# One layer of a hybrid attention and Fourier backbone: where four late modulation chunks and one weight sum stand in the backward stage

## The edit

The four chunks' rows move from behind the second projection half of steps 2, 2, 3 and 4 to ahead of the first half of steps 2, 2, 3 and 3 (the third and fourth step); their outs move to the end of the same steps. The DMA queue issues all four loads in step 1. The sum ("wsum", 1) moves from behind the first projection half of step 1 to ahead of it.

```diff
--- before.py
+++ after.py
@@ -225,27 +225,23 @@
 
     W_LAG, X_LAG = 1, 2
     UP0 = [(m, t) for x, ts in ((0, (2,)), (0, (1,)), (1, (2, 1)), (0, (0,)), (1, (0,))) for t in ts for m in (2 * x, 2 * x + 1)]
-    LATE = {12: 2, 13: 2, 14: 3, 15: 4}
-
-    def late_ada(s):
-
-        out = [("rows", n) for n, at in LATE.items() if at == s]
-        return out + [("out", n) for n, at in LATE.items() if at == s - 1]
+    LATE = {2: (12, 13), 3: (14, 15)}
 
     flow = [("scores", 0)]
     for s in range(NT):
         if s + 1 < NT:
             flow.append(("scores", s + 1))
+        if s == 1:
+            flow.append(("wsum", 1))
+        flow += [("ada", "rows", n) for n in LATE.get(s, ())]
         if s >= W_LAG:
             flow.append(("w", s - W_LAG, 0))
         if s >= X_LAG:
             flow.append(("x", s - X_LAG))
-        if s == 1:
-            flow.append(("wsum", 1))
         flow.append(("o", s))
         if s >= W_LAG:
             flow.append(("w", s - W_LAG, 1))
-        flow += [("ada", what, n) for what, n in late_ada(s)]
+        flow += [("ada", "out", n) for n in LATE.get(s, ())]
         if s < 2:
             flow += [("gate", 2 * s), ("gate", 2 * s + 1)]
         if s in (5, 6):
@@ -744,8 +740,9 @@
 
                 B.take(sp, ("o", s, HK - 1))
                 sp.dma_start(x1[:, j, :], xkeep[P * j:P * j + P, :]).then_inc(s_x1[j], 16)
-                for c in {1: (12, 13), 2: (14,), 3: (15,)}.get(s, ()):
-                    load_chunk(sp, chunk_of[ada2[c]])
+                if s == 1:
+                    for c in range(12, 16):
+                        load_chunk(sp, chunk_of[ada2[c]])
                 if s in (3, 4):
                     load_ff(sp, s - 3, w1_v[:, :, CW * (s - 3):CW * (s - 3) + CW])
 
@@ -1224,6 +1221,8 @@
                         chunk_high(act, len(zin) + c)
                 if s >= W_LAG:
                     squares_w(s - W_LAG, 0)
+                for n in LATE.get(s, ()):
+                    ada_parts(n)
                 if s >= X_LAG:
                     high_2(s - X_LAG)
                 for hp in range(HK):
@@ -1231,9 +1230,6 @@
                     squares(B.take(act, ("o", s, hp))[:, 0:HK * DV], oss[:, c:c + HK], s_oss, DV)
                 if s >= W_LAG:
                     squares_w(s - W_LAG, 1)
-                for what, n in late_ada(s):
-                    if what == "rows":
-                        ada_parts(n)
                 if s < 2:
                     put_gates(2 * s)
                     put_gates(2 * s + 1)
@@ -2240,9 +2236,8 @@
                 if s >= X_LAG:
                     modulate_2(s - X_LAG)
                 gate_o(s)
-                for what, n in late_ada(s):
-                    if what == "out":
-                        mod_cols(ada2[n])
+                for n in LATE.get(s, ()):
+                    mod_cols(ada2[n])
                 if s in (4, 5):
                     chunk_max(dve, F + s - 4)
                 if s == 5:
```

## The computation

```python
ctx_mod = jnp.einsum('d,ldk->lk', jax.nn.silu(c_ctx), w_ada) + b_ada
lat_mod = jnp.einsum('bd,ldk->lbk', jax.nn.silu(c), w_ada) + b_ada[:, None, :]
...
sh_m, sc_m, gt_m, sh_f, sc_f, gt_f = jnp.split(mod.astype(x.dtype), 6, axis=-1)
h = _rmsnorm(x, g_pre_mix) * (1 + sc_m) + sh_m
z = h @ w_in
...
o_f, s_f = _gla_chunked(q, k, v, la_f, s0_fwd)
o_b, s_b = _gla_chunked(flip(q), flip(k), flip(v), flip(la_b), s0_bwd)
o = _rmsnorm(o_f + flip(o_b), g_head).reshape(B, N, V_W) * jax.nn.silu(g)
y_fno = _fourier_mix(u)
y = jnp.concatenate([o, y_fno], axis=-1) @ w_out
x = x + gt_m * _rmsnorm(y, g_post_mix)
h = _rmsnorm(x, g_pre_mlp) * (1 + sc_f) + sh_f
f = jnp.square(jax.nn.relu(h @ w_fc1)) @ w_fc2
x = x + gt_f * _rmsnorm(f, g_post_mlp)
```

## The kernel as it stood

| what | value |
|---|---|
| time, median of 3 runs | 1324.27 us (1312.42 to 1325.47) |
| time of the profiled execution | 1312.15 us |
| span of the profiled execution | 1310.4 us |
| TensorE matmul busy | 1223.2 us (93%) |
| VectorE busy | 676.1 us (52%) |
| ScalarE busy | 417.5 us (32%) |
| GpSimd busy | 212.1 us (16%) |

### Its profile

The page is one execution under the profiler, slowest core; times in us unless marked ns, Lnnn a source line. Parts: engine busy times, 40 slices in busy tenths (PEclk is TensorE's granted clock), DMA queues, the critical chain, the costliest instruction groups (busy, mean ns, idle before and its releaser), DMA issues.

```text
span 1310.4 us, 18938 instructions
## 1 busy us (share of the span) xinstructions
PE 1223.2 (93%) x7485; PEld 714.3 (55%) x7485; DVE 676.1 (52%) x1045; ACT 417.5 (32%) x712; POOL 212.1 (16%) x361
## 2 busy tenths in 40 slices
PE   3689999999878898999999999999999999999995
PEld 2445668878645454566546546446455455455442
DVE  3674585334736665565445454454544545445438
ACT  4554353333544334444203113113113113023013
POOL 1100000112232222211111121121111111111104
PEclk7799999999989999999999999999999999999998
DMA  9932112374221310211201112111121211201003
GB/s 286 333 124 63 33 33 73 117 233 138 85 81 58 120 33 17 81 33 33 65 33 49 49 33 65 33 66 33 33 65 33 65 34 33 65 33 61 5 1 144
DMA packets 73919, 97.25 MB, mean 74 GB/s; under 512 B 3173, under 2 KB 57578, under 8 KB 73834
## 3 DMA queue, kind: packets, MB, share of 16 engines
q1 hardware_dynamic: 73834, 96.04, 22.7%
HBM read 86.33 MB, written 9.70 MB: 73 GB/s over the span
## 4 chain that ended last, share of the span: by engine, by line
PE 58%; DVE 1%; issue 1%; POOL 1%; ACT 1%; POOLq 0%; DVEq 0%; ACTq 0%
PE bank L1287 58%; ACT region L961 1%; DVE region L2313 0%; POOL small L832 0%; DVE region L2289 0%; PE bank L1368 0%; POOL small L781 0%; DVE region L2196 0%; POOL region L889 0%; DVE region L2315 0%; POOL small L830 0%; ACT region L1180 0%; DVE region L2165 0%; DVE region L2128 0%; ACT region L1165 0%
## 5 line engine op out<-in xcount | busy, mean ns | idle before, releaser
L1287 PE MATMUL bank<-whi,region 128*128 128x512 f16 (+1 forms) x1872 | 487.7, 347 | 7.5 <-DVE region L2165 3.3
L1287 PE MATMUL bank<-region,whi 128*128 128x384 f16 (+1 forms) x1776 | 434.7, 327 | 10.6 <-issue 6.8
L1287 PE MATMUL bank<-wlo,region 128*128 128x512 f16 (+1 forms) x936 | 325.0, 347 | 0.0
L1287 PE MATMUL bank<-region,wlo 128*128 128x384 f16 (+1 forms) x888 | 290.3, 327 | 0.0
L1287 PEld LDWEIGHTS bank<-whi,region 128*128 128x128 f16 x1872 | 184.8, 99 | 169.7 <-DVE region L2165 7.5
L1287 PEld LDWEIGHTS bank<-region,whi 128*128 128x128 f16 (+1 forms) x1776 | 173.6, 98 | 127.3 <-issue 8.9
L1287 PE MATMUL bank<-region 128*128 128x384 f16 (+6 forms) x1074 | 168.2, 342 | 15.6 <-DVE region L2180 8.4
L638 ACT ACTIVATE whi<-stage,small 128x2048 f16<-128x2048 f32 (+1 forms) x41 | 80.4, 1961 | 309.4 <-PE bank L1287 291.3
L2289 DVE SCALAR_TENSOR_TENSOR region<-bank,small,region 128x512 f32<-128x512 f32 x126 | 93.4, 749 | 157.0 <-PE bank L1287 156.5
L2216 DVE TENSOR_TENSOR region<-region 128x384 f32<-128x384 f32 x96 | 53.5, 557 | 191.6 <-ACT region L1201 191.6
L1287 PEld LDWEIGHTS bank<-region 128*128 128x128 f16 (+4 forms) x1074 | 102.4, 150 | 75.3 <-issue 18.9
(11 more groups left out here) (164 smaller groups left out, 798.6 us busy)
## 6 DMA issues: line engine op xcount, KB each, us to landing
stage<-in_w_fc SPq DMA_DIRECT2D x32, 1024.0 KB, 5.4
stage<-in_w_ada SPq DMA_DIRECT2D x16, 1024.0 KB, 5.2
region<-in_w_ada SPq DMA_DIRECT2D x8, 1024.0 KB, 11.9
stage<-in_w_in SPq DMA_DIRECT2D x8, 1024.0 KB, 5.7
x_with_position<-region SPq DMA_DIRECT2D x9, 512.0 KB, 5.7
region<-x_with_position SPq DMA_DIRECT2D x9, 512.0 KB, 3.3
out_dram<-region SPq DMA_DIRECT2D x9, 512.0 KB, 2.6
region<-in_x_sample SPq DMA_DIRECT2D x8, 512.0 KB, 10.9
```

Of the source, the lines that this page charges most:

```text
L1287: return nc.tensor.matmul(out, lhsT, rhs, start=start, stop=stop, skip_group_check=True)
```

## Measured

Faster: a run takes 1.1% less time than it did.

| | before | after |
|---|---|---|
| time, median of 20 runs | 1325.35 us | 1309.55 us |
| ratio, after to before | | 0.9891 (0.9865 to 0.9916) |
| time of the profiled execution | 1312.15 us | 1308.66 us |
| span of the profiled execution | 1310.4 us | 1306.9 us |

A forecast was written before the change was run, and what follows sets the result against it. TensorE was taken to bound the kernel in the backward stage. The sum's 2.2 us plus the bank order's 6.5 (8.4 + 2.8 - 3.7 = 7.5, about 1 off) made about 9 us: 1324.27 becomes 1315 us, range 1301 to 1320.

The forecast's parts named there:

- 2.2 us for the sum: Step 1, second projection half: the sum's copy starts some 2.2 us earlier, and the 6.07 us wait falls to about 3.9.
- 3.7 for the waits: Steps 3 to 5: the scores' waits shrink from 8.4 us to 3.7, about 1 us taken off for reappearing waits.
- 2.8 for the slow matmuls behind them: Behind the first and third score wait, 24 matmuls take 3.13 us instead of 1.75, 1.4 us more for each wait.
- the low end of that range: Whole kernel: before's three times spread over 13 us, so a median near 1302 is possible; the range starts at 1301.
- a gain of over 1%: Whole kernel: faster by over 1%, given a chance of 0.30.
- TensorE bounds the stage and a gain there reaches the end: Backward stage: TensorE bounds the kernel, 93% busy over the span, so what is saved there should reach the end whole.
- the weight sum moves its chain by 2.2 us: Step 1: VectorE copies the sum after score work ending near 368.95, not at 371.18; the chain moves up some 2.2 us.
- the scores of steps 3, 4 and 5 wait (2.85, 2.19 and 3.34 us): Steps 3 to 5: scores take banks the projection still holds; two chunks in each of two steps leave their banks free.
- the waits of these three steps shrink from 8.4 us to 3.7: Steps 3 to 5: 1.35 us stays ahead of the projection in steps 4 and 5, an estimated 1 us in step 3.
- 1 us taken off for waits that reappear behind the projection: Bank order: about 1 us taken off the 7.5 us saved, for waits that reappear behind the projection.
- the rows, waiting for a projection bank, and the projection behind them might hold TensorE for over 3 us in both steps: Slower case, the two steps with modulation rows: TensorE held over 3 us in both, early loads delaying x1; then 1330 us.

## Afterwards

### Why the forecast had the direction right and the size too small

The main cause, shown: TensorE's waits in steps 1 to 5 of the backward stage became short or went, and so its clock no longer fell behind them. Against a trace of before that took 1324.33 us, the backward stage (from the last transposes of the Fourier output to the last tile's projection) lost 15.4 us, of which 4.9 us are shorter waits from step 2 on and 9.4 us matmuls that run faster (2.33 in the second projection half of step 1, 7.1 behind it); the rest, 1.0 us, is step 1's second projection half starting sooner. The forecast was 1315 us, 9 us gained; the time is 1309.55 us, 14 us gained by the ratio. Term by term, the forecast had 2.2 us for the sum, 3.7 for the waits and 2.8 for the slow matmuls behind them; 1.0, 4.9 and 9.4 us were measured. The direction and both mechanisms were right. The time lies in the forecast range of 1301 to 1320, but the low end of that range was drawn from the spread of before's times and not from a dearer wait, so the hit owes something to its width; and a gain of over 1%, which came, had been given a chance of 0.30.

- That TensorE bounds the stage and a gain there reaches the end: right. The spans differ by 15.6 us, the stage by 15.4, and the parts ahead of it and behind it by 1.2 and -1.0.
- That the weight sum moves its chain by 2.2 us, because VectorE copies it only after its score work: right. From the start of the score work to the second projection half it is 13.86 us before and 11.53 after, 2.33 less. The wait itself fell from 6.06 to 2.02 us and not to 3.9, since TensorE also came to it 1.7 us later, its matmuls ahead of the wait running at a lower granted clock (0.83 against 0.91); that part is no gain, and the change isn't shown to cause it: with this part of the order left as it was and only the rows' banks changed, the clock there was 0.81.
- That the scores of steps 3, 4 and 5 wait (2.85, 2.19 and 3.34 us) because the modulation rows shift the ring of banks, which are taken strictly in order, so that scores get banks which the projection still holds: right. With the rows left in place and only their banks taken from the other ring, the three waits were gone and the stretch from step 2 to the last step fell from 129.73 to 120.43 us; moving them gave 117.70. The place of the rows and their early loads are worth the remaining 2.7 us.
- That the waits of these three steps shrink from 8.4 us to 3.7, with 1 us taken off for waits that reappear behind the projection: right in sum, a net 3.7 us less waiting in the forecast and 3.9 measured. In steps 3 to 5 waits of 4.45 us stay, though not at the places and with the sizes forecast (0.52 and 0.64, 0.51 and 0.91, 0.96 and 0.91 us, where 1, 1.35 and 1.35 were put ahead of the projection). Another 1.0 us came in steps 2 and 6, which the forecast didn't look at: the wait ahead of the projection in step 6 fell from 1.34 to 0.63 us. That makes the 4.9 us.
- The term that was too small is the price of the matmuls behind a long wait, put at 2.8 us: 1.4 us for each of two waits. It measured 9.4 us. Three things were left out. The second projection half of step 1 took 7.95 us in the trace that was read, against 5.34 in the same trace for 24 such matmuls away from a wait; the number was seen and only the wait in front of it was counted. The slowness doesn't end with the 24 score matmuls: over some 11.5 us behind each score wait the granted clock was 0.73, 0.85 and 0.79, so projection matmuls paid too. And the quick matmuls behind the 2.19 us wait were a matter of that one execution; in another of the same kernel they took 2.94 us, and 3.07 with the sum alone moved. The quick trace explains the smaller part: even in it these matmuls cost some 6.7 us, 2.6 in the projection half of step 1 and 4.15 behind it (busy for 109.18 us, against 105.03 after the change).
- That this is the clock and follows from the waits: shown by a kernel that keeps the old order and only gives TensorE useless matmuls in its four waits. The projection half took 5.35 us instead of 7.68, the score matmuls 1.75 instead of 2.94 to 3.13, the granted clock was 1.00, and the kernel took 0.9947 of before (0.9927 to 0.9967). The page "TensorE: Matmul & The Clock Gate" of the Trainium skill says in its Part 1 that a gate lets only half the pulses through once the engine has been idle. This case agrees, with 0.69, a mix of 1.00 and 0.50, over the half behind the 6 us wait.
- The two parts by themselves: the sum alone 0.996 (0.9937 to 0.9983), the chunks alone 0.9898 (0.9848 to 0.9948), both 0.9891 (0.9865 to 0.9916). The intervals overlap too much to tell whether they add up; in the traces the stage took 167.7 us before, 164.2 with the sum alone, 158.7 with the chunks alone and 152.3 with both. So the sum is worth 3.5 us by itself and 6.3 us on top of the chunks. Nearly all of that difference is one stretch, ahead of step 1's second projection half: it took 30.3 us in both traces of before and 33.3 with the chunks alone, though TensorE does the same there, at granted clocks of 0.86 and 0.91 against 0.82. Which of the two is usual is open, with one or two traces for each kernel.
- That the rows, waiting for a projection bank, and the projection behind them might hold TensorE for over 3 us in both steps, which would have made the kernel slower: they do wait, 0.57 and 0.64 us in step 2 and 0.52 and 0.64 in step 3, too short to matter.

### What to carry to other kernels

In a ring of buffers taken in fixed order, one extra key can make an unrelated later step wait for a slow reader; count which key lies one turn of the ring back before deciding where work goes, and add keys in numbers, or in a ring, that keep that neighbour harmless. Price a wait of TensorE with the slower matmuls behind it, read from the granted clock over the stretch after the wait, as well as with its own length. And profile an execution near the median: a trace of one of the quickest hid part of the cost here.

### What the runs showed of the hardware that was not expected

Keeping TensorE busy with matmuls whose result nobody reads paid: 94 of them, some of which overlap in the trace and which take 10.9 us in all (6.4 us in steps 3 to 5), took about 7 us off the kernel. The same wait of 2.19 us was followed by quick matmuls in one execution of the kernel before (1.75 us for 24) and by slow ones in another (2.94 us), so what a wait of that length costs differs between executions of one program. The same holds ahead of step 1's second projection half: with TensorE's order there unchanged, that stretch took 30.3 us in two traces and 33.3 in two others, with granted clocks of 0.86 and 0.91 against 0.82 and 0.81.
